# Splits of two operand sums moved between the additions of the second step, and four late modulations moved from the first to the last seven-product step

## The chip, the cores and the metric

One Trainium2 chip, eight cores, one launch. Every core computes from its own inputs in HBM, and the time is that of the slowest core in device microseconds (us). A core has TensorE (PE, matmuls into PSUM), VectorE (DVE), ScalarE (ACT), GpSimd (POOL) and SyncE (SP), which here only issues transfers. The engines run their own instruction lists and meet at semaphores: an instruction that waits holds up all that stand behind it on its engine.

## The reference, cut to what matters

```python
# per layer, D_MODEL 1024, SEQ 1024, D_FF 2816, float32
mod = silu(c) @ w_mod + b_mod              # 9 vectors of 1024: shift, scale, gate, three times
h = modulate(rms_norm(x, norm_ffn1), sh1, sc1)
x = x + 0.5 * g1 * ((silu(h @ w_gate) * (h @ w_up)) @ w_down)   # first FFN
h = modulate(rms_norm(x, norm_mix), sh2, sc2)
x = x + g2 * token_mixing(h, ...)          # sliding-window attention and latent attention
h = modulate(rms_norm(x, norm_ffn2), sh3, sc3)
x = x + 0.5 * g3 * swiglu(h, ...)          # second FFN
return rms_norm(x, norm_final)
```

The change lies in the first FFN. The rest matters in one respect: the modulation vectors of the second and third norm (48 of the 72 chunks of 128 values, the "late" ones) have to be there when the first FFN ends.

## The kernel before, in words

**First FFN.** The tokens are split in two halves of 512, and D_FF = 22 tiles of 128 is done in 11 steps of two tiles (`ITERS` 11, `FPI` 2). A step brings six weight chunks of 128 x 1024 (512 KB, `CPI` 6): gate and up for two tiles, and two chunks of the down projection. They land in three buffers `w_raw`, so chunk n is loaded when the last use of chunk n-3 is over (`load_weights`, L574). Each matmul of the reference is three matmuls here, because an operand is split in a high part (ScalarE, a copy that rounds) and a low part (VectorE, the operand minus its high part): high x low, low x high, high x high (L745 to L747).

Steps 0 and 1 are plain: eight blocks of 8 x 3 matmuls for gate and up, then 16 results `y` of the down projection (6 matmuls each), which VectorE adds to `x` (`added`, L1935). The results go through four PSUM banks, so y(n) needs the addition n-4. From step 2 on (`PLAIN` 2) gate and up are done with seven products instead of eight (Strassen-Winograd), in two blocks per step, one for each tile pair. The order of a block is A11, S1, S2, A12, S3, S4, A22, 12 matmuls each. A11 of the next step is put ahead of the down projection of this one. The weights of S1 to S4 are sums of weight tiles (`s_sums`, GpSimd, `sum_weights` L697 and following: S1 and S2 as soon as the chunk has landed, S3 and S4 behind the splits of S1 and S2).

**The operand ring.** Weights for the products are split into a ring of six (`op_hi` by ScalarE, `op_lo` by VectorE): operand m of a step is 0 to 6 for the first block, 7 to 13 for the second, 14 to 17 for the down projection. Operand m may be written when product m-6 is over. Chunk n+3 is loaded behind operand 6 (with n+4), n+5 and n+6 behind operand 13. In step 2, n = 12: chunk 15 waits for op_lo(6), chunk 17 for op_lo(13).

**The sums of h.** The other factor of the products comes from h, which stays the same through all steps: t1, t2, t3 and t4 are sums of quarters of h, four tiles of 128 x 512 each, made once in the second step (step 1). `sums_of_h` lists nine stages of four additions: the first four on VectorE (`first_sums`), five on GpSimd (`sum_h`, L691), each counted in `t_summed`. t2 is complete after stage 5 (`SUMS_AT[2]`), but the stages of t3 and t4 read it; all are complete after stage 9 (`SUMS_AT[4]`). t1, t2 and t4 are split by `split_sums(0)`, `(1)` and `(2)` into `t_hi` (ScalarE, L1342) and `t_lo` (VectorE, L1812). A `t_lo` lies over its own sum, so the sum is lost with it. t3 is split by `split_t3`. S1, S2, S3 and A22 use t1, t2, t3 and t4.

**Results.** ScalarE copies the results of A11, S1, S2 and S3 from PSUM into `res` (`copy_result`, L1436, counted in `copied`); VectorE adds the others (`combine`, L1978, counted in `combined`). S2 is accumulated on top of A11 in bank 0, so it waits for `copied` 1; S3 on top of that waits for `copied` 3; A11 of the second block waits for `combined` 2 of the first. Silu (ScalarE), a product (VectorE, L1985) and a split (L1363, L1990) make `u` for the down projection.

**Late modulation.** Each of the 48 late chunks is one 512 KB load (`late_raw`, one buffer, `load_late` L588) and one VectorE multiply with sum (`late_modulation`, L1753). SyncE's list holds them between the weight loads. VectorE takes six per step: four in the loop over the first block, behind the operands at m = 0, 2, 4 and 6, one in the second block, one between the additions. A late load waits until the one before it has been used. `rest_of_modulation` (L1785 and following) makes scale and gate vectors of them.

## Time and profile before

| | us |
|---|---|
| median of 3 runs | 967.57 |
| lowest, highest | 967.39, 1050.61 |
| the profiled execution, slowest core | 967.53 |
| its span on core 2 | 965.3 |
| spans of all cores | 959.4 to 965.3 |
| TensorE busy on core 2 | 915.5 (95%) |
| VectorE busy | 683.7 (71%) |
| ScalarE busy | 372.2 (39%) |
| GpSimd busy | 155.8 (16%) |

The highest run is a disturbed one, with a lower granted clock on the cores of a die; the others are compared. The span is the time from the first to the last instruction of a core. A busy share says little about what a wait costs: it is read from the timeline of the engine that is waited for, and the name behind a wait ("<-DVE op_lo") is that of the semaphore that came last by the profile, which is a guess where an instruction waits for several.

### The profile page before, as it was taken

The page shows a single profiled execution, that of the slowest core. Times are in us where ns is not written, and L with a number is a line of the kernel's source. Part 1 is how long each engine was busy: PE and PEld are TensorE (multiplying, and loading weights), DVE is VectorE, ACT ScalarE, POOL GpSimd, SP SyncE. Part 2 cuts the span into 40 slices and gives each one's busy share as a digit, 9 for nine tenths or more (in the row PEclk, how much of TensorE's full clock was granted, in tenths as well). Part 3 has the DMA queues.
Part 4 walks back from the last instruction along what each step waited for, and adds up shares of the span by engine and source line. Part 5 has one row for each costly group of instructions (what it writes and reads, how often), then busy time and mean ns, then how long its engine had stood idle before and what let it go on. Part 6 is the DMA issues. An engine that isn't in the chain of part 4 may idle for free.

```text
span 965.3 us, 10823 instructions; the slowest of 8 cores (959.4 to 965.3 us)
## 1 busy us (share of the span) xinstructions
PE 915.5 (95%) x4046; PEld 739.2 (77%) x4046; DVE 683.7 (71%) x950; ACT 372.2 (39%) x589; POOL 155.8 (16%) x112
## 2 busy tenths in 40 slices
PE   7899999999999999999999999999999967989996
PEld 6677888777878888888888888888876743668884
DVE  0499953858778687786877768777488736469975
ACT  4224121433331423324234142331455433368873
POOL 0000038121311213112131121311245000000000
PEclk9999999999999999999999999999999987989998
DMA  8397211052340513405134051240234488039992
GB/s 263 111 292 216 85 32 57 2 155 84 109 154 22 177 63 109 153 25 193 48 107 153 32 182 63 102 147 12 77 129 157 50 227 290 1 106 335 332 328 97
DMA packets 35024, 127.31 MB, mean 132 GB/s; under 512 B 4082, under 2 KB 5274, under 8 KB 34588
## 3 DMA queue, kind: packets, MB, share of 16 engines
q1 hardware_dynamic: 33524, 123.48, 38.6%
q10 hardware_dynamic: 1032, 1.57, 1.4%
q0 software_dynamic: 416, 1.57, 0.5%
q8 instruction: 32, 0.52, 0.2%
q14 instruction: 20, 0.16, 0.0%
HBM read 124.51 MB, written 2.10 MB: 131 GB/s over the span
## 4 chain that ended last, share of the span: by engine, by line
PE 75%; DVE 10%; DMA 9%; issue 2%; POOL 2%; ACT 2%; DVEq 0%; POOLq 0%; ACTq 0%
PE ps L745 19%; PE ps L747 19%; PE ps L746 19%; PE ps L1194 6%; DMA line_dram<-line 3%; PE ps L752 3%; PE ps L1211 3%; DMA w_raw<-wstream_in 2%; DMA bias<-line_dram 2%; POOL acc L675 2%; DVE op_lo L1805 1%; PE ps L1131 1%; DMA late_raw<-w_modT_in 1%; PE ps L1060 1%; DVE w_lo L2215 1%
## 5 line engine op out<-in xcount | busy, mean ns | idle before, releaser
L1935 DVE SCALAR_TENSOR_TENSOR x<-ps,gate_v,x 128x512 f32<-128x512 f32 x176 | 129.3, 747 | 44.0 <-PE ps L747 43.4
L1307 ACT ACTIVATE op_hi<-s_sums 128x512 fp32r<-128x512 f32 x72 | 44.5, 628 | 199.9 <-PE ps L747 102.9
L745 PE MATMUL ps<-h_lo,op_hi 128*128 128x512 f32 x288 | 112.6, 391 | 3.0 <-DVE res L1978 1.8
L745 PE MATMUL ps<-u_lo,op_hi 128*128 128x512 f32 x288 | 112.7, 391 | 0.3 <-DVE u_lo L1990 0.3
L746 PE MATMUL ps<-h_hi,op_lo 128*128 128x512 f32 x288 | 112.1, 389 | 0.0
L747 PE MATMUL ps<-u_hi,op_hi 128*128 128x512 f32 x288 | 112.1, 389 | 0.0
L747 PE MATMUL ps<-h_hi,op_hi 128*128 128x512 f32 x288 | 112.1, 389 | 0.0
L746 PE MATMUL ps<-u_hi,op_lo 128*128 128x512 f32 x288 | 112.1, 389 | 0.0
L1805 DVE TENSOR_TENSOR op_lo<-w_raw,op_hi 128x512 fp32r<-128x512 f32 x90 | 74.8, 832 | 30.9 <-ACT op_hi L1307 29.8
L745 PE MATMUL ps<-t_lo,op_hi 128*128 128x512 f32 x216 | 84.2, 390 | 1.5 <-DVE op_lo L1805 1.2
L1805 DVE TENSOR_TENSOR op_lo<-s_sums,op_hi 128x512 fp32r<-128x512 f32 x72 | 58.0, 816 | 37.9 <-ACT op_hi L1307 37.8
L747 PE MATMUL ps<-t_hi,op_hi 128*128 128x512 f32 x216 | 84.1, 389 | 0.0
L746 PE MATMUL ps<-t_hi,op_lo 128*128 128x512 f32 x216 | 84.0, 389 | 0.0
L1436 ACT ACTIVATE res<-ps 128x512 f32<-128x512 f32 x72 | 42.8, 594 | 76.8 <-PE ps L747 76.8
L1753 DVE CUSTOM_DVE_ANT_0 late_raw<-late_raw,c_act 128x1024 f32<-128x1024 f32 x48 | 59.5, 1240 | 16.9 <-DMA late_raw<-w_modT_in 16.8
L2215 DVE TENSOR_TENSOR w_lo<-raw_h,w_hi 128x1024 fp32r<-128x1024 f32 x51 | 60.6, 1220 | 14.2 <-ACT w_hi L1649 13.1
L710 POOL TENSOR_TENSOR s_sums<-w_raw 128x512 f32<-128x512 f32 x18 | 25.6, 1420 | 266.4 <-DMA w_raw<-wstream_in 266.4
L745 PEld LDWEIGHTS ps<-h_lo,op_hi 128*128 128x128 f32 x288 | 54.1, 188 | 15.8 <-DVE op_lo L1805 4.8
L1307 ACT ACTIVATE op_hi<-w_raw 128x512 fp32r<-128x512 f32 x90 | 55.9, 623 | 19.2 <-DMA w_raw<-wstream_in 12.0
L745 PEld LDWEIGHTS ps<-u_lo,op_hi 128*128 128x128 f32 x288 | 54.1, 188 | 12.0 <-DVE u_lo L1990 0.7
L746 PEld LDWEIGHTS ps<-u_hi,op_lo 128*128 128x128 f32 x288 | 54.1, 188 | 11.4 <-issue 0.2
L747 PEld LDWEIGHTS ps<-h_hi,op_hi 128*128 128x128 f32 x288 | 54.1, 188 | 11.3
(258 smaller groups left out, 1812.4 us busy)
## 6 DMA issues: line engine op xcount, KB each, us to landing
w_raw<-wstream_in SPq DMA_DIRECT2D x91, 512.0 KB, 4.7
raw_h<-wstream_in SPq DMA_DIRECT2D x51, 512.0 KB, 12.9
late_raw<-w_modT_in SPq DMA_DIRECT2D x48, 512.0 KB, 3.5
mod_raw<-w_modT_in SPq DMA_DIRECT2D x24, 512.0 KB, 7.1
x<-xT_in SPq DMA_DIRECT2D x8, 512.0 KB, 10.5
wo_hi<-wo_in SPq DMA_DIRECT2D x1, 3072.0 KB, 14.7
line_dram<-line ACTq DMA_DIRECT2D x1, 1536.0 KB
w_uq<-uq_in SPq DMA_DIRECT2D x1, 1024.0 KB, 7.7
```

The costliest lines, as they stand in the source:

```text
L745: pe.matmul(psum, wh, al, start=start, stop=False, **group)
L746: pe.matmul(psum, wl, ah, start=False, stop=False, **group)
L747: return pe.matmul(psum, wh, ah, start=False, stop=stop, **group)
L752: mm = pe.matmul(ps[:, bank, b:b + 1], tile[:, blk(b)], ones[:, 0:1], start=(start and b == 0), stop=stop, skip_group_check=True)
L1194: mm = pe.matmul(ps[:, bank, 0:w], hx[:, k, :], wx[:, s, cols], start=(k == 0 and term == 0), stop=(k == KC - 1 and term == 2))
L1211: return pe.matmul(ps[:, 2 + b, :], ux[:, c % 2, blk(t)], wx[:, n % SPLIT, half(b)], start=(c == 0 and t == 0 and term == 0), stop=(n == N ...
L1307: act.activation(op_hi[:, m % RING, :], op_source(i, m), ACT.Copy).then_inc(hi_split, 1)
L1436: act.activation(res[:, r, :], ps[:, bank, :], ACT.Copy).then_inc(copied, 1)
L1753: dve.tensor_tensor_reduce(out=late_raw[:], in0=late_raw[:], in1=c_act[:], scale=1.0, scalar=0.0, op0=ALU.mult, op1=ALU.add, accum_out=mod ...
L1805: dve.tensor_tensor(op_lo[:, m % RING, :], op_source(i, m), op_hi[:, m % RING, :].bitcast(F32), ALU.subtract).then_inc(lo_split, 1)
L1935: dve.scalar_tensor_tensor(out=x[:, d, half(h)], in0=ps[:, y_bank(i, n), :], scalar=gate_v[:, 0, d:d + 1], in1=x[:, d, half(h)], op0=ALU.m ...
L2215: dve.tensor_tensor(w_lo[:, n % SPLIT, :], raw2(n), w_hi[:, n % SPLIT, :].bitcast(F32), ALU.subtract).then_inc(lo2_split, 1)
```

## The change

There are three edits, two in the lists of VectorE and ScalarE and one in SyncE's.

- The splits of t2 on VectorE move from behind additions 10 to 13 of the second step to behind additions 4 to 7. Those of t4 move from the first block of step 2 to behind additions 8 to 11. A wait for all sums of h stands in front of each, as `t_lo` overwrites what GpSimd still reads. The low parts of operands 0 and 1 go from behind additions 11 and 13 to behind 12 and 14.
- On ScalarE the split of t2 waits for t2 alone, and the split of t4 goes from step 2 into the second step, ahead of `split_t3`.
- Step 2 has no late modulation in its first block, and SyncE's list has none of the four loads there. All later ones slide by four places, so the last step has four in its first block. `rest_of_modulation` moves from the head of the last step to behind its first block.

```diff
@@ SyncE
-                load_lates(4)
+                load_lates(0 if i == PLAIN else 4)
@@ ScalarE, split_sums(j)
-                act.wait_ge(t_summed, KH * (SUMS_AT[1] + 1 if j == 0 else SUMS_AT[4]))
+                act.wait_ge(t_summed, KH * (SUMS_AT[1] + 1, SUMS_AT[2], SUMS_AT[4])[j])
@@ ScalarE, second_step
                 for m in range(2):
                     op_hi_part(PLAIN, m)
+                split_sums(2)
                 split_t3()
@@ ScalarE, seven_step
                     op_hi_part(i, m)
-                if i == PLAIN:
-                    split_sums(2)
@@ VectorE, split_sums(j, columns)
+                if j > 0:
+
+                    dve.wait_ge(t_summed, KH * SUMS_AT[4])
                 for k in columns:
@@ VectorE, second_step
                     added(1, n)
-                    if n in (10, 11, 12, 13):
-                        split_sums(1, (n - 10,))
-                    if n in (11, 13):
-                        op_lo_part(PLAIN, (n - 11) // 2)
+                    if 4 <= n < 8:
+                        split_sums(1, (n - 4,))
+                    if 8 <= n < 12:
+                        split_sums(2, (n - 8,))
+                    if n in (12, 14):
+                        op_lo_part(PLAIN, (n - 12) // 2)
@@ VectorE, seven_step
-                if last:
-                    rest_of_modulation()
...
                     for m in (4, 5):
                         op_lo_part(i, m)
-                    split_sums(2)
                 for m in range(PRODUCTS):
                     if m >= 3:
                         combine(i, 0, m - 3)
                     op_lo_part(i, m + RING)
-                    if m % 2 == 0:
+                    if m % 2 == 0 and i > PLAIN:
                         late_modulation()
+                if last:
+                    rest_of_modulation()
```

VectorE, from the additions of the second step on, before. `x<-ps,gate_v,x` is an addition, `t_lo` a split of a sum of h, `op_lo` the low part of an operand:

```order
L1935 SCALAR_TENSOR_TENSOR x<-ps,gate_v,x 128x512 x11
L1812 TENSOR_TENSOR t_lo<-t_sums,t_hi 128x512
L1935 SCALAR_TENSOR_TENSOR x<-ps,gate_v,x 128x512
L1812 TENSOR_TENSOR t_lo<-t_sums,t_hi 128x512
L1805 TENSOR_TENSOR op_lo<-w_raw,op_hi 128x512
L1935 SCALAR_TENSOR_TENSOR x<-ps,gate_v,x 128x512
```

The same place after the change:

```order
L1937 SCALAR_TENSOR_TENSOR x<-ps,gate_v,x 128x512 x5
L1814 TENSOR_TENSOR t_lo<-t_sums,t_hi 128x512
L1937 SCALAR_TENSOR_TENSOR x<-ps,gate_v,x 128x512
L1814 TENSOR_TENSOR t_lo<-t_sums,t_hi 128x512
L1937 SCALAR_TENSOR_TENSOR x<-ps,gate_v,x 128x512
```

The splits begin six additions earlier, and there are eight of them in a row of additions where there were four.

VectorE, first block of step 2, before. `h_lo<-res,h_hi` is the split of t3, `late_raw` the late modulation (two rows each), `res<-res,ps` a combine:

```order
L1826 TENSOR_TENSOR h_lo<-res,h_hi 128x512 x4
L1805 TENSOR_TENSOR op_lo<-s_sums,op_hi 128x512 x2
L1812 TENSOR_TENSOR t_lo<-t_sums,t_hi 128x512 x4
L1805 TENSOR_TENSOR op_lo<-w_raw,op_hi 128x512
L1753 ISA late_raw,mod_sum<-late_raw,c_act 128x1024
L1753 ISA mod_sum 128x1
L1805 TENSOR_TENSOR op_lo<-w_raw,op_hi 128x512
L1805 TENSOR_TENSOR op_lo<-s_sums,op_hi 128x512
L1753 ISA late_raw,mod_sum<-late_raw,c_act 128x1024
L1753 ISA mod_sum 128x1
L1978 TENSOR_TENSOR res<-res,ps 128x512
```

And after it:

```order
L1828 TENSOR_TENSOR h_lo<-res,h_hi 128x512 x4
L1804 TENSOR_TENSOR op_lo<-s_sums,op_hi 128x512 x2
L1804 TENSOR_TENSOR op_lo<-w_raw,op_hi 128x512 x2
L1804 TENSOR_TENSOR op_lo<-s_sums,op_hi 128x512
L1982 TENSOR_TENSOR res<-res,ps 128x512
```

Operand 6 now follows operands 4 and 5 directly, and operand 8 is followed directly by the first combine.

ScalarE from the end of the second step to the first copies of step 2, as a difference in the order of its instructions (`t_hi` is a split of a sum of h; the copies `res<-ps` that follow stand behind the last row):

```order
 L1307 ACTIVATE op_hi<-w_raw 128x512
 L1307 ACTIVATE op_hi<-s_sums 128x512
+L1342 ACTIVATE t_hi<-t_sums 128x512 x4
 L1349 ACTIVATE h_hi<-res 128x512 x4
 L1307 ACTIVATE op_hi<-s_sums 128x512
 L1307 ACTIVATE op_hi<-w_raw 128x512
 L1307 ACTIVATE op_hi<-s_sums 128x512 x2
-L1342 ACTIVATE t_hi<-t_sums 128x512 x4
-L1436 ACTIVATE res<-ps 128x512
```

The four splits of t4 leave the place right ahead of the first copy. The last row has a minus only because its line number changes.

TensorE's and GpSimd's orders are the same before and after.

## Rows read from the trace of the kernel before

**Rows 1.** The spans of two cores, from the view of all cores.

```profile
core 2: 965.3 us, clock 0.982
...
core 6: 964.4 us, clock 0.983
```

**Rows 2.** Busy time by stretch on core 2; the first line names the columns.

```profile
core 2: us, PE busy (x) PEld busy (x) DVE busy (x) ACT busy (x) POOL busy (x), PEclk, DMA share, GB/s
...
184.00:225.00 41.00, 37.25 (x161) 29.62 (x160) 29.75 (x45) 17.93 (x32) 6.33 (x5) 1.00 0.42 130
...
292.00:660.00 368.00, 368.00 (x1624) 304.37 (x1623) 275.27 (x383) 117.91 (x206) 71.91 (x49) 1.00 0.30 103
...
950.00:966.00 16.00, 7.36 (x24) 5.57 (x24) 5.53 (x10) 1.74 (x5) 0.00 (x0) 0.76 0.09 33
```

**Rows 3.** Timeline of TensorE: start, duration, instruction, idle time before and releaser.

```profile
181.66 0.39 PE L745 MATMUL ps<-h_lo,op_hi 128*128 128x512 f32 x1
...
188.50 0.47 PE L745 MATMUL ps<-t_lo,op_hi 128*128 128x512 f32 x1 [1.24 <-DVE op_lo L1805]
...
204.21 0.47 PE L745 MATMUL ps<-h_lo,op_hi 128*128 128x512 f32 x1 [1.82 <-DVE res L1978]
...
207.42 0.47 PE L745 MATMUL ps<-t_lo,op_hi 128*128 128x512 f32 x1 [0.21 <-DVE res L1978]
...
224.50 0.50 PE L745 MATMUL ps<-h_lo,op_hi 128*128 128x512 f32 x1 [0.47 <-DVE op_lo L1805]
...
285.35 0.50 PE L745 MATMUL ps<-h_lo,op_hi 128*128 128x512 f32 x1 [0.68 <-DVE op_lo L1805]
...
289.35 0.50 PE L745 MATMUL ps<-u_lo,op_hi 128*128 128x512 f32 x1 [0.28 <-DVE u_lo L1990]
```

**Rows 4.** Timeline of ScalarE, second step to third seven-product block.

```profile
168.02 2.19 ACT L1342 ACTIVATE t_hi<-t_sums 128x512 fp32r<-128x512 f32 x4 [5.94 <-POOL t_sums L691]
...
185.74 2.18 ACT L1342 ACTIVATE t_hi<-t_sums 128x512 fp32r<-128x512 f32 x4
187.82 0.57 ACT L1436 ACTIVATE res<-ps 128x512 f32<-128x512 f32 x1
...
278.64 1.15 ACT L1307 ACTIVATE op_hi<-w_raw 128x512 fp32r<-128x512 f32 x2 [4.21 <-DMA w_raw<-wstream_in]
```

**Rows 5.** Timeline of VectorE in the second step and the first block.

```profile
166.90 0.75 DVE L1935 SCALAR_TENSOR_TENSOR x<-ps,gate_v,x 128x512 f32<-128x512 f32 x1 [0.61 <-PE ps L747]
...
187.44 1.28 DVE L1805 TENSOR_TENSOR op_lo<-s_sums,op_hi 128x512 fp32r<-128x512 f32 x2
...
191.06 0.68 DVE L1805 TENSOR_TENSOR op_lo<-w_raw,op_hi 128x512 fp32r<-128x512 f32 x1
...
198.51 1.29 DVE L1805 TENSOR_TENSOR op_lo<-s_sums,op_hi 128x512 fp32r<-128x512 f32 x1 [5.03 <-ACT op_hi L1307]
200.02 2.24 DVE L1753 CUSTOM_DVE_ANT_0 late_raw<-late_raw,c_act 128x1024 f32<-128x1024 f32 x1 [0.22 <-DMA late_raw<-w_modT_in]
...
203.39 0.67 DVE L1978 TENSOR_TENSOR res<-res,ps 128x512 f32<-128x512 f32 x1
```

**Rows 6.** Timeline of GpSimd around the end of the sums.

```profile
162.88 5.04 POOL L691 TENSOR_TENSOR t_sums<-t_sums,h_lo 128x512 f32<-128x512 f32 x4 [0.73 <-DVE u_lo L1929]
...
196.53 1.29 POOL L710 TENSOR_TENSOR s_sums<-w_raw 128x512 f32<-128x512 f32 x1 [11.36 <-DMA w_raw<-wstream_in]
```

**Rows 7.** Timeline of the queue of SyncE, weight loads.

```profile
191.76 0.81 SPq L574 DMA_DIRECT2D w_raw<-wstream_in  x2
...
271.39 1.99 SPq L574 DMA_DIRECT2D w_raw<-wstream_in  x2
```

**Rows 8.** Timeline of VectorE in the last seven-product step.

```profile
670.81 0.20 DVE L1787 TENSOR_TENSOR mod<-mod_sum,small 128x48 f32<-128x48 f32 x1
...
690.33 0.69 DVE L1805 TENSOR_TENSOR op_lo<-w_raw,op_hi 128x512 fp32r<-128x512 f32 x1 [2.45 <-ACT op_hi L1307]
```

**Rows 9.** Waits of TensorE over the whole run, core 6: total, times, longest.

```profile
PE ps L745 <- DVE op_lo L1805: 3.0, 3, 1.3
```

## Prediction

> **What bounds the kernel now.** I read the view of all cores first: the time is that of the slowest core, core 2 with 965.3 us, and core 6 is 0.9 us behind it [rows 1]. The profiled execution took 967.53 us, so 2.23 us lie around the span; the median of the three runs, 967.57, is 0.04 above it. The table of stretches comes next: from 292 to 660 us TensorE is busy for all of 368.00 us with 1624 matmuls, one per 0.2266 us, at full clock, while in the stretch from 184 to 225 us, the first seven-product step (step 2), it is busy for 37.25 of 41.00 us at the same full clock [rows 2]. So only a wait of TensorE can be won, there is hardly one after step 3 of the first FFN, and the change works on exactly the step with the holes.
>
> The timeline of TensorE names them. A product is 12 matmuls, 12 x 0.2266 = 2.72 us. Step 2's first product starts at 181.66, and fourteen products later (38.07 us) the first product of step 3 should start at 219.73. It starts at 224.50 [rows 3]: 4.77 us are lost, with idle times of 1.24, 1.82, 0.21 and 0.47 us and a slower restart after each. Step 3 loses again: from 224.50 to the restart at 289.35 there are 279 matmuls (12 + 96 + 156 + 12 + 3), 63.2 us, and 64.85 us pass, so 1.6 us are lost [rows 3].
>
> **The first hole** (188.50) is product S2. The profile names op_lo on VectorE, but the count of `copied` that S2 also needs comes from ScalarE: the copy of A11's result starts at 187.82, lasts 0.57 and ends 0.11 us before S2 starts. In front of it on ScalarE stand the four splits of t4 (185.74, 2.18 us) [rows 4]. S2 could start at 181.66 + 2 x 2.72 = 187.10, so the hole costs 1.40 us.
>
> **The second** (204.21) is A11 of the second block, which waits for `combined`, VectorE's L1978 at 203.39 [rows 5]. Backwards: VectorE spent 200.02 to 202.26 on a late modulation, and before that everything waited for GpSimd's sum at 196.53, which waited for chunk 15 [rows 5, 6]. SyncE issues chunk 15 at 191.76, right behind op_lo(6) (191.06 + 0.68) [rows 5, 7]. Issue to sum takes 4.77 us. The third and fourth holes lie further down the same chain, behind later combines and behind chunk 17.
>
> **The change, part by part.**
> 1. ScalarE's splits of t4 leave the place ahead of the copy. The copy can start at 185.74, where the splits started, and is done by 186.3, 0.8 us before S2's 187.10. The first hole goes: 1.40 us.
> 2. VectorE's four splits of t4 leave the place behind op_lo(5). op_lo(5) ends at 187.44 + 1.28 = 188.72, and op_lo(6) takes its place at once instead of at 191.06: 2.34 us earlier [rows 5]. Its ScalarE half follows the copy, about 186.9, and is in time. The load of chunk 15 goes out at 189.4, and with the same 4.77 us GpSimd starts at 194.2.
> 3. From that start to the start of A11 took 204.21 - 196.53 = 7.68 us. Without the late modulation the stretch from 199.80 (198.51 + 1.29) to 202.2 is free, 2.4 us; I give back 0.5, since op_lo(9) and ScalarE's fourth copy end only then. So 5.8 us, and A11 may start at 200.0. TensorE, without hole, arrives at 181.66 + 7 x 2.72 = 200.70. The second hole goes with 0.7 us to spare; the next combine, with a second late modulation gone ahead of it, is also ahead of its product (about 202 against 203.4).
> 4. Second block: op_lo(13) follows ScalarE's copy of A11, whose product ends at 203.42: copy 0.57, op_hi 0.6, op_lo 0.68 end to end, so it is done at about 205.3, 4.6 us behind A11's start. The limit on chunk 17: ScalarE's op on it at 278.64 led to step 4's first product at 285.35, 6.71 us later [rows 3, 4]; seven products are 19.04 us, so that op may be 12.3 us behind A11. In step 2 the load then has 7.7 us to land. Two loads took 4.77; the slowest seen, with three under way, 278.64 - 271.39 = 7.25 [rows 4, 7]. The fourth hole goes too.
> 5. The splits now stand between additions in the second step. An addition takes 0.75 us (166.90), the product behind it comes every 6 x 0.2266 = 1.36 us, with 0.61 idle [rows 5]. Eight splits of 0.68 fit nearly exactly (in sequence 0.60 each). The first one waits for all sums of h, which end at 162.88 + 5.04 = 167.92 [rows 6], 0.3 us after the addition ahead of it. It then meets GpSimd's weight sum; beside such a sum an op of this kind took 1.29 us [rows 5]. So VectorE falls 1.3 us behind. The queue behind the wait is the additions 5 to 15, and TensorE needs their banks: with four banks, addition n-4 is needed when y(n) starts, 4 x 1.36 = 5.44 us after its product was ready, less 1.36 and 0.75: 3.3 us of slack. Cost nothing; it would cost 1 us per us from 3.3 on. op_lo(1) ends at about 181.9, well ahead of S1 at 184.38.
> 6. ScalarE's splits of t2 stop waiting for GpSimd (5.94 us idle ahead of 168.02 [rows 4]) and go into that idle time; those of t4 fit behind op_hi(1), before ScalarE is wanted at 181.9. Nothing.
> 7. The four late modulations and four loads of 512 KB each do not vanish; the whole sequence slides by four and the last step gets them. Steps 3 to 9 keep six each and the same queue order. In the last step VectorE now does what it does in the steps inside 292 to 660, where TensorE has no wait [rows 2], plus `rest_of_modulation` ahead of op_lo(13), five short instructions (0.20 the longest [rows 8]), about 1.0 us. op_lo(13), from 690.33 to 691.02 today (so A11 of that block starts 4.6 us earlier, at 686.4), ends at 692.0, and chunk 65 goes out then, 5.7 us behind A11. Limit 12.3: the load has 6.6 us. I take 0, with bounds 0 and 7.25 - 6.6 = 0.65.
>
> **Sum on core 2:** 4.77 us off, nothing back: 967.53 - 4.77 = 962.76, **962.8 us**. Core 6 has the same holes in the same places and its op_lo waits alone are 3.0 us [rows 9], so it stays behind core 2.
>
> What the trace does not show is a load with all cores in step. Step 2 is where they drift apart today, and afterwards they would enter step 3 together. The range of one load from issue to use is 4.77 to 7.25 us on this core. Where chunk 15 needed 7.25 us, GpSimd would start at 196.7 and A11 at 202.4, which gives 1.75 back.
>
> The Trainium skill ("HBM Reference", "Specifications (TRN2)") says that the two cores of a domain share its bandwidth, and that each gets some 358 GB/s when both stream. An estimate from that figure puts three loads at 4.4 us; the row of 7.25 us is longer, so the trace agrees that they get in each other's way, and not in the size. By the page's figure step 3's load would beat its limit too (6.2 us, rival B) and the sum would be 961.2; by the row it is 962.8.
>
> **Rivals.**
> - **A, the wait moves.** The splits leave, but chunk 15 lands late, with all cores asking at 189.4, so A11 still waits. For it: the sum on GpSimd waits for a load already [rows 6]. Against: the late load that shared the way is gone. Price 1.75: 964.5.
> - **B, step 3 grows.** Core 2 loses 1.6 us in step 3 because chunk 23 took 7.25 us with three loads under way; the second block's A11 starts 180 matmuls behind 224.50, at 265.3, so the limit there is 12.3 - (271.39 - 265.3) = 6.2 us [rows 3, 7]. With the cores in step it could take 8.5, which costs 1.3 more: 964.1. The rule of that page on shared bandwidth speaks for this one.
> - **C, more than the four holes.** In step 3 the load comes in under 6.2 us and core 2 wins another 1.6; then core 6 and its like are close. Or the tail: in the last 16 us the granted clock is 0.76, so part of the last 24 matmuls ran at 1.2 GHz, and they took 7.36 us instead of 24 x 0.2266 = 5.4 [rows 2]. Either gives 961.2. On the tail, the Trainium skill ("TensorE: Matmul & The Clock Gate", "Part 1: The HAM clock gate") says that the number of slow matmuls varies from run to run of one kernel; the one trace cannot show it.
> - **D, slower.** The four late modulations and `rest_of_modulation` in the last step push chunk 65 so far that it is lacking. It decides where that load needs more than 6.6 + 4.8 = 11.4 us; 7.25 is the most seen. At 12 us: 967.53 - 4.77 + 5.4 = 968.2.
> - **E, it doesn't do what it says:** the hole at 188.50 is really op_lo's, as the profile says, and stays (1.40): 964.2. Against: op_lo(2) stands ahead of 187.44 by six instructions.
>
> **How the numbers follow.** The forecast 0.50, with its own range 961.9 to 963.6; A 0.13, B 0.13, C 0.18, D 0.02, E 0.04. The range takes in A, B, C and E with a few tenths for the runs: 960.9 to 965.0. About 2% is what a measurement can tell here, 19 us; no case but a multiple of D reaches it. Faster by over 2% 0.01, slower 0.01, within 0.98.
>
> **What would show it.** Right: S2 starts 5.4 us behind A11, with ScalarE's copy at 185.8 and no t4 split ahead of it; op_lo(6) near 188.7 and SyncE's loads at 189.4; block 2's A11 at 200.7 and step 3's at 219.7 or so; in the second step no TensorE wait; late modulations from the second block of step 2 on, four in the last step, no TensorE wait near 700. Wrong: an idle TensorE before block 2's A11 with GpSimd waiting for the load (A), a longer wait at step 3's end than 1.6 us on the slowest core (B), or TensorE waits between 690 and 705 (D).

## The result: 3 us of the 4.8 forecast

| | before | after |
|---|---|---|
| median, us | 967.71 | 964.50 |
| ratio of the two, with its 95% interval | | 0.9969 (0.9957 to 0.9980) |
| the profiled execution | 967.53 | 964.91 |
| its slowest core | 2 | 0 |
| spans of all cores | 959.4 to 965.3 | 957.5 to 962.7 |

The ratio is worth 3.0 us (1.9 to 4.2). The forecast was 4.77 us, 962.8 us. The kernel is faster by less than the bound of 2%, and the forecast lies outside the interval; the measured 964.5 also lies outside the forecast's own range (961.9 to 963.6), and inside the wide one that takes in the rivals (960.9 to 965.0). Whatever the kernel, some executions have the cores of a die at a lower granted clock and run longer: here and below they are left out of medians, ratios and means (three of the nine before), and where a profile fell on one, only marks that it left undisturbed are read.

The view of all cores after the change, which answers to [rows 1]:

```profile
core 0: 962.7 us, clock 0.980
...
core 2: 960.6 us, clock 0.984
core 3: 962.0 us, clock 0.981
...
core 5: 962.2 us, clock 0.982
```

Core 2 went from 965.3 to 960.6 us, 4.7 us less. But in this execution it isn't the slowest: core 0, at 960.0 before, takes 962.7 us. Busy over the span of core 0 are TensorE 916.0 us, VectorE 683.0, ScalarE 372.9 and GpSimd 154.1; core 2 had nearly the same before, so nothing was made cheaper, only waits went.

**Step 2 on core 2.** Busy time by stretch, as in [rows 2]:

```profile
core 2: us, PE busy (x) PEld busy (x) DVE busy (x) ACT busy (x) POOL busy (x), PEclk, DMA share, GB/s
184.00:225.00 41.00, 41.00 (x181) 33.72 (x181) 28.53 (x40) 17.92 (x32) 9.69 (x7) 1.00 0.28 90
```

TensorE is busy for all of the 41.00 us, where it was busy for 37.25, and 181 matmuls fit where 161 did. Its timeline, as in [rows 3]:

```profile
181.57 0.39 PE L745 MATMUL ps<-h_lo,op_hi 128*128 128x512 f32 x1
...
187.11 0.47 PE L745 MATMUL ps<-t_lo,op_hi 128*128 128x512 f32 x1
...
200.80 0.39 PE L745 MATMUL ps<-h_lo,op_hi 128*128 128x512 f32 x1
...
219.84 0.39 PE L745 MATMUL ps<-h_lo,op_hi 128*128 128x512 f32 x1
```

S2 starts at 187.11 (forecast 187.1, before 188.50), A11 of the second block at 200.80 (200.7, before 204.21), A11 of step 3 at 219.84 (219.7, before 224.50). All four holes are gone, and none came in their place on this core.

ScalarE, as in [rows 4]: the splits of t2 and of t4 are both done before step 2, and the copy of A11's result stands at 186.42.

```profile
161.90 2.18 ACT L1342 ACTIVATE t_hi<-t_sums 128x512 fp32r<-128x512 f32 x4
...
169.67 2.18 ACT L1342 ACTIVATE t_hi<-t_sums 128x512 fp32r<-128x512 f32 x4
...
185.81 0.63 ACT L1307 ACTIVATE op_hi<-s_sums 128x512 fp32r<-128x512 f32 x1 [1.67 <-POOL s_sums L720]
186.42 0.60 ACT L1437 ACTIVATE res<-ps 128x512 f32<-128x512 f32 x1
```

The copy comes 0.6 us later than the 185.8 of the forecast, behind an op_hi that waited for GpSimd, and ends at 187.02, when S2 may start. The margin that was put at 0.8 us is 0.1.

VectorE and SyncE's queue, as in [rows 5] and [rows 7]:

```profile
166.81 0.75 DVE L1937 SCALAR_TENSOR_TENSOR x<-ps,gate_v,x 128x512 f32<-128x512 f32 x1 [0.61 <-PE ps L747]
167.88 1.77 DVE L1814 TENSOR_TENSOR t_lo<-t_sums,t_hi 128x512 fp32r<-128x512 f32 x1 [0.32 <-POOL t_sums L691]
169.57 0.74 DVE L1937 SCALAR_TENSOR_TENSOR x<-ps,gate_v,x 128x512 f32<-128x512 f32 x1
170.23 1.12 DVE L1814 TENSOR_TENSOR t_lo<-t_sums,t_hi 128x512 fp32r<-128x512 f32 x1
...
181.42 0.68 DVE L1804 TENSOR_TENSOR op_lo<-s_sums,op_hi 128x512 fp32r<-128x512 f32 x1
...
189.26 1.28 DVE L1804 TENSOR_TENSOR op_lo<-w_raw,op_hi 128x512 fp32r<-128x512 f32 x2
```

```profile
189.96 0.80 SPq L574 DMA_DIRECT2D w_raw<-wstream_in  x2
```

The splits fill the idle time between the additions. The first waited 0.32 us for the sums (forecast 0.3) and TensorE never waited for an addition. op_lo(6) starts at 189.26 (forecast 188.7), chunk 15 is issued at 189.96 (189.4, before 191.76). GpSimd's sum of it, as in [rows 6], starts 3.64 us later and not 4.77, so the chain is again on time:

```profile
193.60 1.29 POOL L710 TENSOR_TENSOR s_sums<-w_raw 128x512 f32<-128x512 f32 x1 [7.83 <-DMA w_raw<-wstream_in]
```

**Where the gain stops being a gain.** Three marks of TensorE were read on each core: the start of the down projection of step 2 (D2), that of step 3 (D3), and the first total of squares at the end of the first FFN (T, L752). Where nothing waits, D2 to D3 takes 59.84 us and D3 to T 433.93.

| us | core 0 | 1 | 2 | 3 | 4 | 5 | 6 | 7 |
|---|---|---|---|---|---|---|---|---|
| D2 before | 225.71 | 227.24 | 227.39 | 225.47 | 227.76 | 226.06 | 228.15 | 226.51 |
| D2 after | 222.74 | 222.59 | 222.56 | 223.18 | 222.82 | 223.46 | 223.17 | 222.60 |
| T before | 720.23 | 721.59 | 723.10 | 719.45 | 722.11 | 720.55 | 723.29 | 720.44 |
| T after | 718.05 | 716.54 | 716.90 | 718.13 | 717.15 | 718.79 | 717.90 | 716.52 |
| T gain | 2.18 | 5.05 | 6.20 | 1.32 | 4.96 | 1.76 | 5.39 | 3.92 |
| end after T, before | 239.8 | 240.6 | 242.2 | 239.9 | 241.5 | 242.1 | 241.1 | 240.2 |
| end after T, after | 244.6 | 241.3 | 243.7 | 243.9 | 243.9 | 243.4 | 240.8 | 240.9 |

At D2 the cores used to be 2.7 us apart and are now within 0.9. The latest D2 moves from 228.15 to 223.46, by 4.7 us, as forecast; the average D2 moves by 3.9 us only, since the other cores had less to lose in step 2 (core 3 wins 2.3 us). Between D3 and T, cores 0, 3 and 5 now lose 1.5, 1.2 and 1.2 us (before 0.2 at the most). But before the change it was cores 2 and 6 that lost there, 0.9 and 0.6 us, with 1.0 and 0.8 between D2 and D3 on top. The latest T moves from 723.29 to 718.79, by 4.5 us. Behind T, five cores take 1.3 to 4.8 us longer than before, and the end moves by 2.6 us only. In this pair of executions, then, 0.2 us of the gain at D2 are given back by T, and 1.9 us behind T.

The first kind of loss, on core 0 in step 4 (TensorE, ScalarE, SyncE's queue):

```profile
340.92 0.50 PE L745 MATMUL ps<-h_lo,op_hi 128*128 128x512 f32 x1 [0.48 <-DVE op_lo L1804]
```

```profile
334.20 1.15 ACT L1307 ACTIVATE op_hi<-w_raw 128x512 fp32r<-128x512 f32 x2 [4.01 <-DMA w_raw<-wstream_in]
```

```profile
307.76 0.80 SPq L574 DMA_DIRECT2D w_raw<-wstream_in  x2
308.91 18.75 SPq L588 DMA_DIRECT2D late_raw<-w_modT_in  x4
327.94 2.07 SPq L574 DMA_DIRECT2D w_raw<-wstream_in  x2
```

It is rival B's wait, one step on: the weight loads stand behind four late loads in the queue, go out at 327.94, are used 6.26 us later, and ScalarE's op on them is late for step 5's A11. It costs 0.64 us with the slower restart, of the 1.4 us that this core loses between its marks of steps 3 and 4.

The second kind, the clock. Stretches behind T, cores 0 and 7 after the change:

```profile
core 0: us, PE busy (x) PEld busy (x) DVE busy (x) ACT busy (x) POOL busy (x), PEclk, DMA share, GB/s
715.00:735.00 20.00, 17.92 (x75) 13.73 (x74) 14.26 (x19) 10.95 (x16) 11.20 (x8) 0.91 0.35 108
...
core 7: us, PE busy (x) PEld busy (x) DVE busy (x) ACT busy (x) POOL busy (x), PEclk, DMA share, GB/s
715.00:735.00 20.00, 17.64 (x80) 13.42 (x79) 15.70 (x19) 11.69 (x18) 12.24 (x8) 1.00 0.46 164
```

The same work takes about 1 us longer on core 0. Before the change seven cores showed 1.00 here and one (core 7) 0.91; now seven show 0.91 and one 1.00. From T to the first latent query (L1019) it is 57.0 us where the clock fell and 56.0 where it did not. Core 0's timeline shows the place:

```profile
718.05 1.05 PE L752 MATMUL ps<-consts,acc 128*128 128x1 f32 x8 [1.28 <-POOL acc L675]
...
720.36 0.63 PE L747 MATMUL ps<-u_hi,op_hi 128*128 128x512 f32 x1
720.78 0.63 PE L745 MATMUL ps<-u_lo,op_hi 128*128 128x512 f32 x1
```

TensorE waits 1.28 us, does eight products of one column, and soon after its matmuls of 512 columns come every 0.43 us, the pitch of the 1.2 GHz level, and not every 0.23. The chain of the end, core 0 after:

```profile
740.51 4.37 DMA w_raw<-wstream_in
744.91 31.93 DMA line_dram<-line
777.46 18.14 DMA bias<-line_dram
...
856.93 12.81 PE ps L1194 x72
...
948.49 7.33 PE ps L1211 x24
```

and the same pieces on core 2 before:

```profile
748.48 31.93 DMA line_dram<-line
781.03 17.52 DMA bias<-line_dram
...
859.77 12.77 PE ps L1194 x72
...
951.08 7.37 PE ps L1211 x24
```

T to the store of the line: 26.86 us after, 25.38 before, 1.5 more, of which the clock explains 1.0. Store to the first of the 72 matmuls: 112.02 against 111.29, mostly the load of the bias. Those to the tail: 91.56 against 91.31. The tail at the lower clock (7.33 us) was there before, too, on core 2 (7.37). Core 0 itself had a fast one before:

```profile
947.46 5.75 PE ps L1211 x24
```

So of the 4.8 us that core 0 takes longer behind T than in its own row of before, the lower clock at the two places is 1.0 + 1.6.

### The profile page after: what moved, and what is told of

It reads as the page before. It is cut to its first block, busy times and chain, and to the rows that moved or that the text cites. A ratio compares the mean times of both kernels' runs of the same rounds, so it can differ in the third digit from the quotient of the medians.

```text
span 962.7 us, 10831 instructions; the slowest of 8 cores (957.5 to 962.7 us)
## 1 busy us (share of the span) xinstructions
PE 916.0 (95%) x4046; PEld 740.8 (77%) x4046; DVE 683.0 (71%) x950; ACT 372.9 (39%) x589; POOL 154.1 (16%) x112
## 4 chain that ended last, share of the span: by engine, by line
PE 80%; DMA 8%; DVE 7%; ACT 2%; issue 2%; POOL 2%; DVEq 0%; POOLq 0%; ACTq 0%
PE ps L745 21%; PE ps L747 21%; PE ps L746 21%; PE ps L1194 6%; DMA line_dram<-line 3%; PE ps L752 3%; PE ps L1211 3%; DMA bias<-line_dram 2%; DMA w_raw<-wstream_in 2%; POOL acc L675 2%; PE ps L1131 1%; PE ps L1060 1%; DVE w_lo L2218 1%; PE ps L1063 1%; DMA late_raw<-w_modT_in 1%
## 5 line engine op out<-in xcount | busy, mean ns | idle before, releaser
L1804 DVE TENSOR_TENSOR op_lo<-w_raw,op_hi 128x512 fp32r<-128x512 f32 x90 | 72.5, 809 | 19.8 <-ACT op_hi L1307 18.5
L746 PEld LDWEIGHTS ps<-u_hi,op_lo 128*128 128x128 f32 x288 | 54.3, 189 | 11.6 <-issue 0.2
L747 PEld LDWEIGHTS ps<-u_hi,op_hi 128*128 128x128 f32 x288 | 54.4, 189 | 11.4
```

What stands on the lines that cost most here:

```text
L746: pe.matmul(psum, wl, ah, start=False, stop=False, **group)
L747: return pe.matmul(psum, wh, ah, start=False, stop=stop, **group)
L1804: dve.tensor_tensor(op_lo[:, m % RING, :], op_source(i, m), op_hi[:, m % RING, :].bitcast(F32), ALU.subtract).then_inc(lo_split, 1)
```

## Experiments

Each was timed beside the kernel before on its chip.

### One half at a time

**ScalarE's move alone**, on the kernel before:

```diff
                 for m in range(2):
                     op_hi_part(PLAIN, m)
+                split_sums(2)
                 split_t3()
...
                     op_hi_part(i, m)
-                if i == PLAIN:
-                    split_sums(2)
```

> The kernel before with ScalarE's splits of t4 alone moved into the second step; VectorE's splits of t4 and the late modulations stay. Theory (S2 waits for ScalarE's copy behind those splits): S2 starts 5.4 us behind A11 (187.1) instead of 6.8, and nothing else, since chunk 15 is still issued at about 191.8 and the second block's A11 still starts at about 204.2: time within 0.3 us of before. Rival (S2 waits for the op_lo that the profile names): S2 stays at 188.5.

Ratio 1.0015 (1.0005 to 1.0026): 1.5 us dearer (0.5 to 2.5), where 0.3 at the most was expected; what makes it dearer was not tried. But in its trace (core 2) S2 has no hole, and the hole has moved:

```profile
186.91 0.39 PE L747 MATMUL ps<-t_hi,op_hi 128*128 128x512 f32 x1
187.13 0.39 PE L745 MATMUL ps<-t_lo,op_hi 128*128 128x512 f32 x1
...
203.09 0.47 PE L745 MATMUL ps<-h_lo,op_hi 128*128 128x512 f32 x1 [2.19 <-DVE res L1977]
```

```profile
191.82 0.80 SPq L574 DMA_DIRECT2D w_raw<-wstream_in  x2
```

So the releaser that the profile named for 188.50 (op_lo) was the wrong one; the wait was for ScalarE's copy, and rival E falls. And 1.40 us less in front made the next wait longer, 2.19 us where it was 1.82, because VectorE's splits still held chunk 15 until 191.82. A11 of the second block is still 1.1 us earlier (203.09; 204.2 was expected), and this is lost again before D2, which stays at 225.4 to 229.1 (before 225.5 to 228.2). The gain of the first hole is not worth anything without the rest.

**The splits without the late modulations.** The kernel after, with loads and multiplies of late chunks as before:

```diff
-                load_lates(0 if i == PLAIN else 4)
+                load_lates(4)
...
-                    if m % 2 == 0 and i > PLAIN:
+                    if m % 2 == 0:
                         late_modulation()
```

> The changed kernel with the late modulations and rest_of_modulation where they were before: all splits moved. Theory: S2 at 187.1, chunk 15 issued at 189.4, the second block's A11 at 194.2 + 7.7 = 201.9 with a wait of about 1 us left; step 3's A11 at about 221.5, 3 us ahead of before. If the late part of the changed kernel's span was lengthened by the late modulations in the last step, then here that part is as short as before; if it was lengthened by the TensorE clock at an earlier moment, it is lengthened here too.

Two executions count, 965.41 and 964.72 us, too few for an interval. On core 2:

```profile
202.27 0.47 PE L745 MATMUL ps<-h_lo,op_hi 128*128 128x512 f32 x1 [0.70 <-DVE res L1982]
...
221.81 0.50 PE L745 MATMUL ps<-h_lo,op_hi 128*128 128x512 f32 x1
```

Step 3 starts at 221.81 (221.5 was expected): the splits alone bring 2.7 us of the 4.66 that core 2 won in step 2. The lower clock behind T shows on three cores, with the late modulations where they were.

**The late modulations without the splits**, on the kernel before:

```diff
-                load_lates(4)
+                load_lates(0 if i == PLAIN else 4)
...
-                    if m % 2 == 0:
+                    if m % 2 == 0 and i > PLAIN:
                         late_modulation()
```

(and `rest_of_modulation` behind the first block, as in the change)

> The kernel before with the late modulations of step 2's first block and rest_of_modulation moved alone: the splits stay. Theory: S2 stays at 188.5, chunk 15 at 191.8, the second block's A11 at 196.5 + 5.8 = 202.3, no later hole in step 2; step 3's A11 at about 221.4, 3.1 us ahead of before. Last step without a TensorE wait although it carries four late modulations.

Ratio 0.9979 (0.9967 to 0.9992), 2.0 us. Core 2:

```profile
188.57 0.47 PE L745 MATMUL ps<-t_lo,op_hi 128*128 128x512 f32 x1 [1.25 <-DVE op_lo L1805]
...
202.29 0.39 PE L745 MATMUL ps<-h_lo,op_hi 128*128 128x512 f32 x1
...
221.33 0.39 PE L745 MATMUL ps<-h_lo,op_hi 128*128 128x512 f32 x1
```

The first hole stays, the others are gone, and step 3 starts at 221.33, 3.2 us earlier than before. The halves (2.7 and 3.2) add up to more than the whole (4.66): each shortens the same wait for `combined`. In this profile cores 4 and 5 lose 2.7 and 2.6 us between D3 and T (436.60 and 436.51 against 433.93), which pushes the latest T to 721.0 although no D2 is later than 224.94. Losses between step 3 and T so come without any change to the splits; that they also come without the moved late modulations is seen on core 2 before (0.9 us) and on core 3 of ScalarE's move alone (2.7 us).

### Is it the moved work, or the earlier time?

**Delayed.** The kernel after, with 21 matmuls (21 x 0.2266 = 4.76 us) ahead of step 2, which put the cores back where the kernel before had them:

```diff
                             pe.wait_ge(uf_done, 4 * PLAIN)
+                            for _ in range(21):
+                                pe.matmul(ps[:, bank, :], op_hi[:, 0, blk(0)], bh[:, 0, :], start=True, stop=True)
```

> The changed kernel with 21 more matmuls (4.76 us) ahead of step 2's first product: they write a bank that the product then overwrites. It has all moved work, but its clock time from there on is that of before. Theory A (the granted clock at the end of the first FFN and in the tail depends on when they come): from the first total of squares to the latent queries (L752 to L1019) 56.0 us on most cores as before, instead of 57.0 on seven of eight. Theory B (the moved late modulations lengthen that part): 57.0 on most cores here too. Time 967 to 968.5 by A, 969 to 970 by B.

Ratio 1.0018 (1.0000 to 1.0035), and 969.52 us in the profiled execution: against the kernel after (0.9969) the 4.76 us are all paid, which shows that they were on the path. D2 lies at 227.1 to 227.9 and T at 721.1 to 723.4. The stretch behind T is A's (56.0 us on six cores; the lower clock on two, 0 and 7, with the same moved work that came with seven), so the moved work alone doesn't set the clock. The time is B's all the same, 1.7 us above before. A row that fits: here every core pays 4.76 us ahead of D2, where before they lost 2.8 to 5.5 us in step 2, 4.1 on average, so the average D2 is 227.4 and not 226.8.

**The kernel after, again**, on two other chips:

> The changed kernel once more, for a second profile. What is open: on seven of eight cores of its first profile the granted clock is 0.91 in 715 to 735 us, on one of eight before. If that comes from the earlier time or from the moved work, it is seen on at least six cores again; if it is a matter of the single execution, on about as many as in the other kernels here (12 of 40 cores), so one to four. Step 3 begins at 222.5 to 223.5 on all cores again, with the last core at the first total of squares (L752) at 717.5 to 719.5.

> The changed kernel again, beside the two below on one chip: 3.0 to 4.4 us ahead of before. From step 3 to the first total of squares 434.1 to 435.5 us by core, the granted clock 0.91 in 715 to 735 us on one to seven cores.

Ratios 0.9954 (0.9932 to 0.9976) and 0.9966 (0.9955 to 0.9977), 4.5 and 3.3 us, with 0.9969 at first; the three intervals overlap. The lower clock behind T was on four and on three cores. D2 is 222.57 to 223.60 and 222.69 to 223.52, as at first: what step 2 leaves is the same each time. Behind D3 it isn't: in the third profile core 5 takes 435.76 us to T (433.93 unhindered), core 3 435.07. Over all counted runs on the chip of the third, the average span of a core falls from 963.6 to 960.7 us, 2.9, and that of the slowest core from 966.5 to 963.3; on the chip of the second it is 963.6 to 960.1 and 966.6 to 962.0, from three runs of the kernel after.

### The clock kept up

Matmuls whose results are not used, in front of the two places at which the clock fell, on the kernel after and on the one before:

```diff
                     if last and n == KC + 3:
+                        for _ in range(6):
+                            pe.matmul(ps[:, 0, :], op_hi[:, 2, blk(0)], u_hi[:, 0, half(0)], start=True, stop=True)
                         total(0)
...
                 turn_inner(NG - 1)
+                for _ in range(8):
+                    pe.matmul(ps[:, 0, :], w_hi[:, 0, 0:P], w_hi[:, 0, 0:HALF], start=True, stop=True)
                 down2(NG - 1)
```

> The changed kernel with TensorE kept busy at two places where it waits: six more matmuls (1.36 us) ahead of the first total of squares in the last step and eight (1.8 us) ahead of the last down projection, into banks that nobody reads any more. Theory (the granted clock falls behind these waits and costs 1.0 us at the first and 1.6 to 2 us at the second on the cores it hits): clock 1.00 in 715 to 735 us on all eight cores, the last 24 matmuls in 5.8 us on all, time 1.5 to 3 us under that of the changed kernel, 961.5 to 963. Rival (the drop is due to something else): 0.91 stays on some cores and the time is that of the changed kernel or up to 1 us longer.

> The kernel before with the same fourteen matmuls. Theory: its clock is kept up too, and it was low on one core at the first place and two at the second, core 2 among these, so it gains 1 to 2 us (966). The difference between this and the changed kernel with them is then what the change is worth without the clock: by the forecast 4.8 us less what load waits in steps 3 to 9 take, so 3.5 to 4.8; if the clock is not what the forecast missed, 3.0 to 3.3 as measured.

```profile
948.67 5.72 PE ps L1213 x24
```

The tail (chain of waits, after with the extra matmuls) falls from 7.33 to 5.72 us, and all eight cores of both kernels show 1.00 in the stretch 715 to 735, as they do in two later profiles with the same lines. The time: ratio 0.9952 (0.9933 to 0.9972) with the change, 0.9985 (0.9970 to 1.0000) without; medians 963.44 and 966.87. The change is then worth 0.9952 / 0.9985 = 0.9967, 3.2 us by ratio and 3.4 by medians. On the same chip the kernel after had 0.9954 without the extra matmuls and 0.9952 with them, where 1.5 to 3 us less were expected. These ratios would allow some 2 us either way. The spans say more, as they average over eight cores: with the extra matmuls the average core is 1.7 us shorter in the kernel before (963.6 to 961.9) and 1.1 in the kernel after (960.1 to 959.1), so the clock is paid for. But it is paid on both sides: with them the change is worth 2.8 us on the average core, without them 3.5. So the clock is not where the missing 1.8 us went, as far as these runs can tell.

### Is it the late loads?

**Small late loads.** Every late load but the first cut from 512 to 64 KB, and the multiply taken from `c_act` alone, on the kernel after and before. The modulation vectors of the second and third norm are then not the reference's.

```diff
-                sp.dma_start(late_raw[:], w_modT[len(EARLY_MODS) + m]).then_inc(late_landed, 16)
+                if m == 0:
+                    sp.dma_start(late_raw[:], w_modT[len(EARLY_MODS) + m]).then_inc(late_landed, 16)
+                else:
+                    sp.dma_start(late_raw[:, 0:P], w_modT[len(EARLY_MODS) + m][:, 0:P]).then_inc(late_landed, 16)
...
-                    dve.tensor_tensor_reduce(out=late_raw[:], in0=late_raw[:], in1=c_act[:], scale=1.0, scalar=0.0,
+                    dve.tensor_tensor_reduce(out=late_raw[:], in0=c_act[:], in1=c_act[:], scale=0.001, scalar=0.0,
```

> The changed kernel with 47 of the 48 late loads cut from 512 KB to 64 KB each (an eighth of the columns) and the late multiplies taken on c_act alone, of the same size and at the same places, so the modulation vectors of the second and third norm are not the reference's; every wait stays. Theory (what is lost between step 3 and the end of the first FFN is waiting for weight loads that share the way with late loads and with the other cores' loads): from step 3's start of the down projection to the first total of squares the unhindered 434.1 to 434.3 us on all eight cores, and steps 2 and 3 without a hole; the last core at the total at 717.5 or earlier instead of 718.2 to 718.8. Rival (VectorE's work or anything but the loads): 435 and more on some cores as in the changed kernel.

> The kernel before with the same small late loads and multiplies on c_act. Theory: the hole ahead of S2 (1.40 us) stays; the one ahead of the second block's A11 gets shorter, since VectorE no longer waits for a late load and chunk 15 has its way free, by 0.2 to 1.5 us; the ones of step 3 go; the cores reach the total within 1 us of each other, at 720 to 721, where they were 719.5 to 723.3. The distance to the same edit on the changed kernel is then 3 to 3.5 us. Rival: the holes of step 2 are those of before, as it is the work and not the load that sets them.

Read here are the marks up to T of cores 0 to 5; the whole times, 996.15 and 996.42 us beside 998.29 of the kernel before on this chip, say nothing. After: D2 to D3 59.84 to 59.90 us and D3 to T 433.92 to 434.04 on all six, T 716.28 to 717.35. Before: 59.84 and 433.92 to 434.05, T 717.81 to 720.16, with the first hole (1.24 us idle) still there, and 0.9 to 1.2 us of the second on three of the six. So the cores are 2.4 us apart at T, not the 1 us expected, and the latest T is 2.8 us behind that of the kernel after (3 to 3.5 expected). With small late loads none of these cores waits behind step 3's start, in either kernel. So the waits between D2 and T come from the late loads; which core and step they fall on differs from one execution to the next. Whether it is the bytes that share the way, or VectorE waiting for a late chunk (11.6 us in all on core 2 of the kernel after, none with small loads), these runs don't tell apart.

**After with a later fourth late chunk, and the extra matmuls**; the extra matmuls alone as its neighbour on the chip. The late modulation that stood ahead of op_lo(13) goes behind addition 12, and its load behind chunk n+8:

```diff
-                load_lates(0 if i == PLAIN else 4)
+                load_lates(0 if i == PLAIN else 3)
...
                 load_weights(n + 8)
-                load_lates(1)
+                load_lates(2)
...
-                    if m % 2 == 0 and i > PLAIN:
+                    if m in (0, 2, 4) and i > PLAIN:
                         late_modulation()
...
-                    if n == 7:
+                    if n in (7, 12):
                         late_modulation()
```

> The changed kernel with the fourteen matmuls at the two waits, again, to have it beside the changed kernel: clock 1.00 in 715 to 735 us on all cores, time 0.5 to 2 us under the changed kernel.

> As e11, and the late modulation that stands ahead of op_lo(13) moved behind the addition 12, with its load behind the weight loads of the down projection; step 2 has none in its first block, the last step three. Theory (the waits of TensorE in steps 3 to 9 come from weight loads that go out late and with a late load beside them): op_lo(13) ends 1 us earlier, 59.84 us in step 3 and 433.9 to 434.3 us from there to the total on nearly all cores, time 0.5 to 1.5 us under e11. Rival (the other core's loads are what they wait for): the same spread as in e11, 434.0 to 435.9, and its time.

| | ratio to before | latest T | D3 to T | spans | average core, all runs | slowest core, all runs |
|---|---|---|---|---|---|---|
| before | | | | | 963.6 | 966.5 |
| after | 0.9966 (0.9955 to 0.9977) | 719.24 | 433.97 to 435.76 | 957.9 to 962.2 | 960.7 | 963.3 |
| with extra matmuls | 0.9957 (0.9941 to 0.9973) | 721.25 | 433.99 to 437.64 | 955.8 to 962.6 | 959.4 | 962.1 |
| and the later late chunk | 0.9941 (0.9929 to 0.9954) | 717.32 | 433.95 to 434.42 | 957.7 to 959.8 | 959.2 | 960.6 |

The first columns behind the ratio are of the profiled execution, the last two are mean spans over the counted runs (12, 8, 6 and 5).

The worst core of the second line (core 1, waits of TensorE over the run: total, times, longest, us):

```profile
PE ps L745 <- DVE op_lo L1808: 1.8, 2, 1.1
...
PE ps L745 <- DVE u_lo L1998: 0.9, 3, 0.3
```

With the late chunk out of op_lo(13)'s way neither wait is left on any core, T is within 0.73 us on all cores, and the end within 2.1. The kernel of the last line is 5.7 us ahead of the kernel before, and on this chip its interval lies just below that of the kernel after, with the extra matmuls and the later chunk together. What the late chunk alone adds is 0.9941 / 0.9957, 1.5 us, but those two intervals overlap. The last two columns show its kind: the average core stays where it was (959.4, 959.2), and the slowest comes 1.5 us closer to it.

## Why the prediction missed, step by step

- **Part 1, S2's hole: right.** S2 at 187.11. ScalarE's move alone took the hole away with op_lo as before, so the profile's name was wrong and the reading of ScalarE's row right. The margin was 0.1 us and not 0.8; the op_hi that waits for GpSimd ahead of the copy was left out of the sum.
- **Part 2, chunk 15: right.** op_lo(6) and the load are each 0.6 us later than forecast, as the copy, and the load took 3.64 us where 4.77 was put, so GpSimd's sum was 0.6 us early.
- **Part 3, A11 of the second block: right on six cores**, 200.80 against 200.7. On cores 3 and 5 it starts 0.4 and 0.5 us late. That is what rival A describes, at a quarter of its price (1.75). Its number, 964.5, is the measured one by luck.
- **Part 4, the fourth hole: right.** 219.84 against 219.7.
- **Parts 5 and 6, the splits in the second step: right.** Two splits took 1.77 and 1.12 us instead of 1.29 and 0.60, and the slack of 3.3 us held them: the additions fell 1.8 us behind at the most and 0.25 at the last (182.02), without a wait on TensorE.
- **Part 7, the last step: right.** No wait on TensorE near 700 on any core, D3 to T at 434.08 on core 7 with the four late chunks moved there. Rival D falls.
- **The sum, 967.53 - 4.77: this is the step that failed.** Core 2's sum in one execution was taken for the time, with nothing back and core 2 staying the slowest. Three things were wrong in it.
- **The size: 4.77 us is what core 2 lost in step 2.** The eight cores lost 2.8 to 5.5 us there, 4.1 on average, and the average D2 moved by 3.9. Core 6 did not have "the same holes": its fourth is 1.31 us and not 0.47.
- **"Core 2 stays the slowest": wrong.** A sum for all eight cores would not have shown it: taking off each core's own distance to the best D2 after (222.56) leaves ends at 956.5 to 960.4 us, and core 2 is still the last. What does not hold is that the rest of each core's time stays. Core 2 was slow in that execution also by 1.9 us of waits between D2 and T and by 1.2 us more than the average behind T, and in the next execution both fell on others: core 0 ends 5.8 us behind its sum (956.9). In 20 counted runs of the kernel before on one chip core 2 was the slowest in two, and seven of the cores had their turn; in the nine runs of the kernel after it was core 0, 1, 4, 5 or 6. So what carries over is about what the average core wins: 2.9 and 3.5 us on the two chips where the kernel was timed again, with 3.3 and 4.6 for the slowest.
- **"Nothing back": wrong.** It was asked of core 2's step 2 and last step alone. The steps between them were taken as free of waits from core 2's stretch 292 to 660, one core in one execution. In the profiles single cores lose up to 4.8 us between D2 and T, behind late loads, with the late modulations moved or not. Rival B put that at 1.3 us for one core in step 3; in the runs it wanders over steps 3 to 9 and over the cores. Averaged over the cores it is 0.4 to 0.8 us in four profiles with the late modulations where they were, 0.6 to 1.3 in seven with them moved, 0.2 with the later late chunk and nothing with small late loads. So the change itself gives back some 0.4 us there, by averages that overlap.
- **Core 2's own end, 960.6, matches its forecast (965.3 - 4.77 = 960.5) by two errors that cancel**: it won 6.2 us at T, 1.4 more than step 2's holes, since the waits behind step 3's load (rival C's first half) went as well, and it took 243.7 us from T on and not 242.2, 1.5 more.
- **The clock.** Rival C expected a gain of a fast tail; in the profile the tail of the slowest core stayed slow (7.33 us) and the place behind T lost 1.0 us on seven cores. The kernels with extra matmuls show that the clock costs the kernel before no less than the kernel after, so it doesn't explain the miss.

The Trainium skill ("TensorE: Matmul & The Clock Gate", "Part 1: The HAM clock gate") says of the matmuls at a kernel's start that the number of slow ones varies from run to run of one kernel. The same is seen here late in the kernel, in its three profiles: the stretch behind T had the lower clock on seven, four and three cores.

What stays open is the part behind T. In the first pair of profiles the latest T gained 4.5 us and the end 2.6, and of these 1.9 us the clock explains 1.0. The chains put another 0.5 between T and the store of the line, where after the change a load of `w_raw` stands in the chain, and 0.6 into the load of the bias (18.14 against 17.52); no run took these apart. Whether the cores hinder one another more there, now that they arrive together, was not tried.

## What to carry to other kernels

When the time is that of the slowest of several cores, one profile says what each core lost in that execution, and not what it will lose in the next. Take what a change saves in its own place from all cores, as an average, and expect the slowest core to win about that; what the slowest core lost elsewhere is partly its luck. Compare the average and the slowest span over several runs: they tell a change that shortens the work from one that draws the cores together. Read the stretches that you take as free on all cores, and where two kinds of loads share a queue, expect a wait there on one core or another in each execution. And try a part of a change alone before crediting it: here the first hole, filled alone, was worth nothing.

## What the runs showed of the hardware

- **A releaser can be the wrong name.** With two semaphores the profile put 1.24 us to VectorE's op_lo; ScalarE's copy was what S2 waited for.
- **VectorE beside GpSimd.** A split that takes 0.68 us alone took 1.77 and 1.12 us in the rows at 167.88 and 170.23. GpSimd's sums ran at that time:

```profile
167.79 1.31 POOL L710 TENSOR_TENSOR s_sums<-w_raw 128x512 f32<-128x512 f32 x1
169.18 1.63 POOL L713 TENSOR_TENSOR s_sums<-s_sums,w_raw 128x512 f32<-128x512 f32 x1
```

The first split ends 0.55 us behind the end of the first sum (169.65 and 169.10), the second 0.54 behind that of the second (171.35 and 170.81): each was done about one split's time after GpSimd was. The Trainium skill ("SBUF — State Buffer", "🔬 SBUF: two separate sides") says that VectorE, with two operands in SBUF, and GpSimd share a pair of ports which one of them holds for a whole instruction, while the other is blocked. By that rule, the trace agrees: a split started beside a sum waits for its end, so it costs the rest of the sum and its own time.

- **The clock** falls to the 1.2 GHz level at the same two places on some cores and not on others, with the same program and inputs: one, two, three, four or seven cores of eight behind the first total. It did so in none of the four profiles with six matmuls ahead of it.
- **Loads.** Issue to use of a pair of 512 KB weight loads was 3.64 us on core 2 in step 2 and 6.26 on core 0 in step 4, behind four late loads. With 47 of the 48 late loads cut to 64 KB, six cores needed 433.92 to 434.05 us from D3 to T, in both kernels; with the full loads single cores needed up to 437.64.
